# Phase 1 of a gated RG-LRU decoder block in 512-token tiles, with one product moved to GpSimd

### What is the reference?

```python
h = rmsnorm(x, norm_g)
z = h @ w_in                                   # 1024 -> 5120 columns
xa, ga, xb, gb, ma, mb = split(z, [1024, 1024, 512, 512, 1024, 1024])
xa = causal_depthwise_conv(xa, conv_w, conv_b) # 4 taps
r, i = sigmoid(block_diag(xa, w_a)), sigmoid(block_diag(xa, w_x))
log_a = -8 * r * softplus(-lam)
u = sqrt(-expm1(2 * log_a)) * (i * xa)         # root times gated input
ya = scan(exp(log_a), u) * silu(ga)            # h_t = a_t h_(t-1) + u_t
yb = scale * group_linear(multi_window_mean(xb) - xb) * silu(gb)   # windows 2, 4, 8, 16
m = sigmoid(ma) * (ya @ w_proj_lru) + sigmoid(mb) * (yb @ w_proj_pool)
x = x + m @ w_out
x = x + sigmoid(rmsnorm(x, g2) @ w_ple_gate) * (p @ w_ple_proj)
y = rmsnorm(x, final_g)
```

### Which lines change?

Tiles are 512 tokens long and there are 8 of them; a step does one chunk of 128 features over 512 tokens, so that a product is 512 columns wide and a conv tap is one operation in place of two of 256. There are 64 steps as before. The merge lags by 11 steps in place of 7, and the doubled merges of the first steps are gone. The product of gated input and root is a tensor_tensor on GpSimd, and its factor 0.5 goes into the 0.25 of ya; it stands before the window additions on even steps and after them on odd ones. The projections' weights (pl, pp) are cast into DRAM and read back step by step into three buffers; ya is double in place of triple, hT triple in place of fourfold. The first tile's root comes from squares of xT, summed on VectorE, spread by one f32 product, and formed by Ln and Exp on ScalarE. The later tiles' roots go through DRAM and a broadcast load in place of the products with a diagonal; their rows are loaded and squared in four pieces. Weights are loaded one block at a time, in the order of the steps. Phase 2 reads m in the same 256-token pieces.

```diff
 NSEQ = 2
-T = 256
+T = 512
 NT = NSEQ * SEQ // T
-NQ = 4 * NT
-MLAG = 7
-RLAG = 1
+NQ = 8 * NT
 GLAG = 3
+MLAG = 11
 LAST = NQ + MLAG
 U = 128
 NU = NSEQ * SEQ // U
...
-        w_pl = sb("w_pl_sb", [128, 8, 8, 128], BF16)
-        w_pp = sb("w_pp_sb", [128, 8, 4, 128], BF16)
-        hT = [sb("hT%d" % i, [128, 8, T], BF16) for i in range(4)]
-        ya = [sb("ya%d" % i, [128, 8, T], BF16) for i in range(3)]
-        yb = [sb("yb%d" % i, [128, 4, T], BF16) for i in range(3)]
-        tha = sb("tha", [128, 2, T], F32)
-        thb = sb("thb", [128, 2, T], F32)
-        mT = [sb("mT%d" % i, [128, 2, T], BF16) for i in range(2)]
+        wp = [sb("wp%d" % i, [128, 12, 128], BF16) for i in range(3)]
+        hT = [sb("hT%d" % i, [128, 8, T], BF16) for i in range(3)]
+        x0 = sb("x0", [128, 8, T], F32)
+        ya = [x0[:, 4 * i:4 * i + 4, :].bitcast(BF16).rearrange("p a (b t) -> p (a b) t", b=2) for i in range(2)]
+        yb = [sb("yb%d" % i, [128, 4, T], BF16) for i in range(2)]
...
+                def load_wp(n):
+
+                    if n < 8:
+                        e.wait_ge(d_scrp[n // 2], 32)
+                    if n >= 3:
+                        filled1(e, "pp", n - 3)
+                    e.dma_start(out=wp[n % 3][:], in_=scr_wp[n % 8]).then_inc(d_wp[n % 3], 16)
...
+                    if j is not None:
+                        e.wait_ge(p_rs, 2 * j)
+                        e.dma_start(out=rs_scr[j], in_=stat1[:, 1, j, :]).then_inc(d_rs, 16)
...
+                    if j is not None:
+                        if j >= 2:
+                            e.wait_ge(v_h, 8 * j)
+                        e.wait_ge(d_rs, 16 * j)
+                        e.dma_start(out=rbc[:], in_=rs_scr[j].rearrange("p b -> (p b)").partition_broadcast(128)).then_inc(d_rb, 16)
...
-                def rstd_diag(j):
-
-                    rstd(stat1[:, 0, j, :], stat1[:, 1, j, :], a_ss, 2 * j + 2, p_rs, j, 2)
-                    e.wait_ge(p_rs, 2 * j + 2)
-                    if j >= 1:
-                        filled1(e, "rb", j - 1)
-                    for h in range(2):
-                        e.tensor_scalar(out=dgr[:, h, :], in0=identf[:], scalar1=stat1[:, 1, j, h:h + 1], scalar2=None,
-                                        op0=ALU.mult).then_inc(p_dg, 1)
+                def input_of_scan(p):
+                    e.wait_ge(a_sq, p + 1)
+                    e.wait_ge(v_xi, p + 1)
+                    e.tensor_tensor(out=bx[p % 4][:], in0=bx[p % 4][:], in1=be[p % 3][:], op=ALU.mult).then_inc(p_u, 1)
...
+                    if q <= 6:
+                        load_step(q + 4)
+                    if 3 <= q <= 6:
+                        cast_proj(q - 3)
+                        load_merge(q - 3)
+                    if q == 20:
+                        e.dma_start(out=scr_wout, in_=w_out_d).then_inc(d_scrw, 16)
+                    if q == 22:
+                        e.dma_start(out=scr_wpe, in_=w_pe_d).then_inc(d_scrw, 16)
+                    if q == 24:
+                        e.dma_start(out=scr_wpg, in_=w_pg_d).then_inc(d_scrw, 16)
...
+                    if q % 2 == 0 and 0 <= p < NQ:
+                        input_of_scan(p)
...
+                        e.tensor_tensor(out=pb2[:, 1:L], in0=xbs[:, 1:L], in1=xbs[:, 0:L - 1], op=ALU.add).then_inc(p_pl, 1)
+                        if c >= 1:
+                            e.wait_ge(p_pl, n0 + 1)
+                            e.tensor_tensor(out=pb3[:, 3:L], in0=pb2[:, 3:L], in1=pb2[:, 1:L - 2], op=ALU.add).then_inc(p_pl, 1)
+                        if c >= 2:
+                            e.wait_ge(p_pl, n0 + 2)
+                            e.tensor_tensor(out=pb2[:, 7:L], in0=pb3[:, 7:L], in1=pb3[:, 3:L - 4], op=ALU.add).then_inc(p_pl, 1)
+                        if c >= 3:
                             e.wait_ge(p_pl, n0 + 3)
...
+                            e.tensor_tensor(out=pb3[:, 15:L], in0=pb2[:, 15:L], in1=pb2[:, 7:L - 8], op=ALU.add).then_inc(p_pl, 1)
...
+                    if q % 2 == 1 and 0 <= p < NQ:
+                        input_of_scan(p)
...
-                def project(what, i, w, blk, src, nk):
+                def project(what, i, w, src, nk):
 
                     bank, full = claim1(e, what, i)
-                    for c in range(2):
-                        for k in range(nk):
-                            ins = e.matmul(bank[:, c, :], lhsT=w[:, blk + c, k, :], rhs=src[:, k, :], start=(k == 0),
-                                           stop=(k == nk - 1))
+                    for k in range(nk):
+                        ins = e.matmul(bank[:], lhsT=w[:, k, :], rhs=src[:, k, :], start=(k == 0), stop=(k == nk - 1))
                     ins.then_inc(full, 1)
...
+                    if n >= 0:
+                        e.wait_ge(d_wp[n % 3], 16 * (n // 3 + 1))
+                        if n % 8 == 0:
+                            e.wait_ge(v_ya, n + 8)
+                        project("pl", n, wp[n % 3][:, 0:8], ya[n // 8 % 2], 8)
+                        if n % 8 == 0:
+                            e.wait_ge(v_yb, n // 2 + 4)
+                        project("pp", n, wp[n % 3][:, 8:12], yb[n // 8 % 2], 4)
...
+                def square_rows(i):
+
+                    e.wait_ge(d_xin, 16 * (i + 1))
+                    e.activation(out=xin[:], in_=xin[:], func=AF.Square,
+                                 accum_out=stat1[:, 0, i // 4 + 1, i % 4:i % 4 + 1]).then_inc(a_ss, 1)
...
+                def tap(q, i):
                     if i == 0:
...
+                        e.wait_ge(p_xs, q + 1)
+                        e.wait_ge(a_xs, q + 1)
+                        e.wait_ge(a_c3, q + 1)
+                    else:
+                        e.wait_ge(v_cv, 3 * q + i)
+                    y = bx[q % 4]
+                    e.scalar_tensor_tensor(out=y[:], in0=xs[q % 2][:, i:i + T], scalar=col(CW + i * 8 + q % 8), in1=y[:],
+                                           op0=ALU.mult, op1=ALU.add).then_inc(v_cv, 1)
...
                     if q < NQ:
-                        s, x, y = q % 4, xs[q % 2], bx[q % 4]
-                        e.wait_ge(p_xs, q + 1)
-                        e.wait_ge(a_xs, q + 1)
-                        for tap in range(3):
-                            for c in range(2):
-                                if tap == 0:
-                                    e.wait_ge(a_c3, 2 * q + c + 1)
-                                else:
-                                    e.wait_ge(v_cv, 6 * q + 2 * tap + c - 1)
-                                e.scalar_tensor_tensor(out=y[:, c, :], in0=x[:, c, tap:tap + T],
-                                                       scalar=col(CW + tap * 8 + 2 * s + c), in1=y[:, c, :], op0=ALU.mult,
-                                                       op1=ALU.add).then_inc(v_cv, 1)
-                    jh = (q + 2) // 4
...
-                        e.wait_ge(a_sq, p + 1)
-                        e.wait_ge(v_xi, p + 1)
-                        e.scalar_tensor_tensor(out=bx[p % 4], in0=bx[p % 4], scalar=0.5, in1=be[p % 3][:], op0=ALU.mult,
-                                               op1=ALU.mult).then_inc(v_u, 1)
...
+                        e.wait_ge(p_u, p + 1)
+                        e.wait_ge(a_a, p + 1)
+                        if p >= 16:
+                            e.wait_ge(p_ca, p - 15)
+                        e.tensor_tensor_scan(out=be[p % 3][:], data0=ba[p % 3][:], data1=bx[p % 4][:],
+                                             initial=carry[:, seq, sp:sp + 1], op0=ALU.mult, op1=ALU.add).then_inc(v_sc, 1)
```

More of the change, by code:

```diff
@@ L31, with norms, rows_at, rms_at @@
 NCST = 76
-HBA, HBX, HPSC, CH, MH, TMP = 76, 84, 92, 96, 104, 105
-def merges(q):
-    if q < MLAG + 4:
-        return []
-    if q < MLAG + 8:
-        return [q - MLAG - 4, q - MLAG]
-    return [q - MLAG] if q - MLAG < NQ else []
+HBA, HBX, HPSC, CH, MH, TMP, EP = 76, 84, 92, 96, 104, 105, 113
+ADDS = (0, 1, 3, 6, 10)
+def norms(q):
+    j, s = q // 8 + 1, q % 8
+    if j >= NT:
+        return []
+    if j == 1:
+        return [(1, k) for k in {5: (0, 1), 6: (2, 3, 4), 7: (5, 6, 7)}.get(s, ())]
+    return [(j, k) for k in {4: (0, 1), 5: (2, 3), 6: (4, 5), 7: (6, 7)}.get(s, ())]
+def rows_at(q):
+    if q < 5:
+        return q - 1 if q >= 1 else None
+    j, s = (q + 3) // 8 + 1, (q + 3) % 8
+    return 4 * (j - 1) + s if s < 4 and j < NT else None
+def rms_at(q):
+    if q == 5:
+        return 1
+    return q // 8 + 1 if q % 8 == 1 and q >= 9 and q // 8 + 1 < NT else None
 def ring1():
@@ L47, in ring1 @@
     for q in range(LAST):
+        n = q - MLAG
         names = []
-        if q % 4 == 2 and q // 4 + 1 < NT:
-            names.append(("rb", q // 4 + 1))
         if q < NQ:
             names.append(("xa", q))
-        if 0 <= q - RLAG < NQ:
-            names += [("r", q - RLAG), ("i", q - RLAG)]
+        if 0 <= q - 1 < NQ:
+            names += [("r", q - 1), ("i", q - 1)]
         if 0 <= q - GLAG < NQ:
```

(148 more changed lines are left out.)

483 lines of the change are left out of this document (186 added, 297 removed).

### Where does the old version spend its time?

The page is one execution under the profiler, slowest core; times in us unless marked ns, Lnnn a source line. Parts: engine busy times, 40 slices in busy tenths (PEclk is TensorE's granted clock), DMA queues, the critical chain, the costliest instruction groups (busy, mean ns, idle before and its releaser), DMA issues.

```text
span 1168.8 us, 27129 instructions; the slowest of 8 cores (1157.4 to 1168.8 us)
## 1 busy us (share of the span) xinstructions
PE 1059.8 (91%) x8448; PEld 823.4 (70%) x8448; DVE 923.4 (79%) x1547; ACT 763.1 (65%) x1396; POOL 374.4 (32%) x680
## 2 busy tenths in 40 slices
PE   1767889969999999999999999999997999999994
PEld 0556778858888888888888888888883444444442
DVE  1689965849898998989889898898843777777775
ACT  1788855647777878768787787876721555555553
POOL 4755511222333332233222343232201333333331
PEclk9998999979999999999999999999998999999998
DMA  9999181350211202212021220100055455555542
GB/s 195 179 192 188 47 140 48 49 108 20 84 59 42 74 20 79 63 43 74 20 73 43 64 72 26 55 24 11 15 170 207 133 172 160 163 170 171 170 153 75
DMA packets 54557, 112.54 MB, mean 96 GB/s; under 512 B 5120, under 2 KB 26752, under 8 KB 54016
## 3 DMA queue, kind: packets, MB, share of 16 engines
q1 hardware_dynamic: 41424, 89.67, 23.7%
q0 software_dynamic: 12848, 21.11, 13.0%
q10 hardware_dynamic: 144, 0.04, 0.0%
HBM read 106.73 MB, written 29.88 MB: 117 GB/s over the span
## 4 chain that ended last, share of the span: by engine, by line
PE 56%; DVE 14%; issue 12%; DMA 8%; ACT 7%; POOL 1%; DVEq 1%; ACTq 0%; POOLq 0%; SPq 0%
PE ps L542 33%; PE qs L652 9%; PE qs L638 9%; DMA xin<-x 4%; DVE hT L825 2%; PE qs L659 2%; DMA m_scr<-mT 2%; ACT bx L725 2%; DVE bx L893 2%; DVE sgb L881 2%; DMA xT<-xT 2%; DVE thb L860 1%; DVE be L914 1%; DVE bx L957 1%; PE tp L668 1%
## 5 line engine op out<-in xcount | busy, mean ns | idle before, releaser
L542 PE MATMUL ps<-hT,w_f_sb 128*128 128x256 bf16 x3072 | 379.4, 279 | 26.9 <-DVE hT L825 21.6
L542 PEld LDWEIGHTS ps<-hT,w_f_sb 128*128 128x128 bf16 x3072 | 307.3, 100 | 70.1 <-issue 28.6
L542 PE MATMUL ps<-hT,w_m_sb 128*128 128x256 bf16 x2048 | 235.8, 272 | 12.2 <-DVE sgb L881 12.2
L893 DVE SCALAR_TENSOR_TENSOR bx<-xs,cst,bx 128x256 f32<-128x256 f32 x384 | 219.3, 636 | 30.4 <-ACT bx L725 29.8
L542 PEld LDWEIGHTS ps<-hT,w_m_sb 128*128 128x128 bf16 x2048 | 198.8, 98 | 40.5 <-issue 17.7
L495 POOL TENSOR_SCALAR be<-be 128x512 f32<-128x512 f32 x64 | 62.4, 975 | 239.3 <-ACT be L755 235.4
L652 PE MATMUL qs<-w_pg_sb,x1nT 128*128 128x512 bf16 x512 | 120.9, 379 | 2.6 <-ACT x1nT L801 2.6
L638 PE MATMUL qs<-w_out_sb,mI 128*128 128x512 bf16 x512 | 117.6, 384 | 6.0 <-DMA mI<-m_scr 4.7
L542 PE MATMUL ps<-ya,w_pl_sb 128*128 128x256 bf16 x1024 | 122.2, 273 | 0.0
L404 POOL TENSOR_SCALAR stat<-stat 128x1 f32<-128x1 f32 (+1 forms) x80 | 42.6, 533 | 222.3 <-ACT x1n L806 145.6
L542 PEld LDWEIGHTS ps<-ya,w_pl_sb 128*128 128x128 bf16 x1024 | 100.2, 98 | 11.6
(11 more groups left out here) (94 smaller groups left out, 1715.9 us busy)
## 6 DMA issues: line engine op xcount, KB each, us to landing
xT<-xT SPq DMA_DIRECT2D x64, 256.0 KB, 5.1
xr<-x SPq DMA_DIRECT2D x32, 512.0 KB, 3.6
y<-xr SPq DMA_DIRECT2D x32, 512.0 KB, 2.7
xin<-x SPq DMA_DIRECT2D x31, 512.0 KB, 3.9
m_scr<-mT SPq DMA_DIRECT2D x64, 128.0 KB, 1.7
mI<-m_scr SPq DMA_DIRECT2D x16, 512.0 KB, 4.9
w_f_sb<-w_in POOLq DMA_DIRECT2D x12, 512.0 KB, 29.9
w_m_sb<-w_in POOLq DMA_DIRECT2D x8, 512.0 KB, 48.8
```

The source lines that it names most:

```text
L542: ins = e.matmul(bank[:, c, :], lhsT=w[:, blk + c, k, :], rhs=src[:, k, :], start=(k == 0), stop=(k == nk - 1))
L893: e.scalar_tensor_tensor(out=y[:, c, :], in0=x[:, c, tap:tap + T], scalar=col(CW + tap * 8 + 2 * s + c), in1=y[:, c, :], op0=ALU.mult, op1 ...
```

### How long did it take before?

| | |
|---|---|
| time, three runs | 1167.89, 1168.99, 1332.71 us; median 1168.99 us |
| the profiled execution: span of its slowest core | 1168.8 us (the eight cores 1157.4 to 1168.8 us) |
| TensorE, products | busy 1059.8 us, 91%, 8448 of them |
| VectorE | busy 923.4 us, 79% |
| ScalarE | busy 763.1 us, 65% |
| GpSimd | busy 374.4 us, 32% |
| DMA | 112.54 MB, mean 96 GB/s |

### Faster or slower?

Slower: a run takes 0.71% more time than it did.

The kernel with the change took 1177.38 us (median of 5 runs, 1175.68 to 1180.28) beside 1169.31 us before: ratio 1.0071, 95% interval 1.0049 to 1.0093. It is slower, by 0.7%, where 1130 us had been forecast. The 1332.71 us of one run before belongs to a slower state, with a lower clock on the cores of one die, and such runs are left out of every ratio. The profiled execution's span is 1178.7 us (before 1168.8 us).

A forecast was written before the change was run, and what follows sets the result against it. TensorE was taken to bound phase 1; from 1169 us, 32 us off the 64 steps and 7 us off the start, with phase 2 unchanged, gave 1130 us, range 1104 to 1162 us.

The forecast's parts named there:

- TensorE bounds the steady state: Phase 1, 600 to 760 us: TensorE is busy for 156.9 of 160 us at full granted clock, VectorE for 144.2.
- about 0.5 us of 12.35 us a step goes: Phase 1 on TensorE: halved matmuls save 0.5 us a step in overhead, f32 products and small waits; -32 us over 64 steps.
- the start nets -7 us: Start of phase 1: weights serve 8 steps in place of 4, but the pipeline is 11 steps deep; net -7 us.
- VectorE is relieved by 2.3 us of 11.1 a step: VectorE, phase 1: three taps at about 0.68 us replace six of 0.60, one product less; mostly off the path.
- GpSimd can bear the product: GpSimd, phase 1: takes about 1.08 us more per step, and was idle for two thirds of the time.
- the strongest way to the other side: Odd steps: product waits behind GpSimd's window additions, TensorE idles 1 us in each of 64 steps; 1194 us; over 2% slower 0.11.
- row loads fall beside the casts of phase 2's weights again: Phase 1's row loads still coincide with casts of phase 2's weights; counted within the start's net -7 us, not sized alone.

### Why was the prediction wrong?

(A step is the work of one chunk of 128 features over 512 tokens, of which phase 1 has 64. A merge is the last work on such a chunk, done some steps later: the products of the gates' and the two projections' weights, which give m. The root is the inverse root by which a tile's rows are scaled.)

The kernel went from 1169.3 to 1177.4 us, where 1130 us had been forecast. The main cause: the steady state gained what was forecast, and the steps before step 21 lost more than that. The change sent the second tile's inverse root through DRAM and back while the DMA engines were full of weights that nobody needed yet, and VectorE, which runs in program order, waited for it with the conv taps of step 5 behind it. The store of 2 KB took 18.8 us and the broadcast 14.9 us; VectorE sat idle for 31.8 us, TensorE for 37.3 us. With the root spread on chip the kernel took 1156.5 us in place of 1177.4. With nothing altered but the bulk loads of merge and projection weights issued three steps later, it took 1156.1 us, with the store in 5.8 us and the broadcast in 6.4. That is not the whole miss: with either repair the kernel is still some 26 us above the forecast.

- That TensorE bounds the steady state: right. From 600 to 760 us it was busy for 156.9 us before and for 159.2 us after.
- That about 0.5 us of 12.35 us a step goes, 32 us in all, in overhead per product, f32 products and small waits: right. Between steps 21 and 63 a step went from 12.34 to 11.79 us, 23.2 us in 42 steps; 0.55 x 64 = 35 us. The width itself is a small part of it. In unbroken stretches from 400 to 760 us the 256-column products start 109.15 ns apart on average, 218.3 ns for two, and the 512-column ones 215.8 ns apart, which saves 0.14 us in the 54.5 pairs of a step. The waits for sgb were 11.2 us in 40.5 steps, 0.28 us each, and do not show after; the f32 products that spread the root were about one a step at 112 ns. Together that is 0.53 us. The Trainium skill, TensorE: Matmul & The Clock Gate, section "Wait — 56ns, not 53.3ns?", gives 215.7 ns between the starts of 512-column products, of which about 2.5 ns is a fixed cost of each; the trace agrees.
- That the start nets -7 us: this is the step that failed. Up to step 21 the change lost 34.5 us: step 21 begins 10.9 us later than before the change, and four merges fewer have been done by then, which take 23.6 us at the end. The forecast also counted 0.55 us a step as gained in these 21 steps (12 us), so that its term for the start comes to about +46 us. The prediction saw the DMA engines full (share 1.06 from 60 us on) and the row loads, and then priced the new way of the root at nothing. It didn't place in time the first root that goes this way, the second tile's: its store is issued at 90.7 us, inside the full stretch, and the first scaling that needs it stands between two taps on VectorE.
- The rest of the start: the second tile's four row loads take 7.5 to 13.5 us each behind the same bulk loads, one after the other through one buffer. With them left out as well as the root, the kernel took 1144.7 us, against 1159.7 us with the rows and the first tile's root used for the second. So root and rows together are 32.7 us of the 46.
- That VectorE is relieved by 2.3 us of 11.1 a step: wrong in size. A tap was priced by another 512-wide operation, at 0.68 us, but the taps took 1.10 us on average from 400 to 760 us, and 0.95 us with the product taken off GpSimd again. VectorE is busy for 315.2 of these 360 us, 10.3 us a step, 0.8 us less than before. That cost nothing that shows: TensorE is busy for 358.3 of the same 360 us.
- That GpSimd can bear the product: right. It took 5.4 us a step from 400 to 760 us in place of 3.9, so 1.5 us more where 1.08 had been counted, but with the product back on VectorE the time was 1179.2 us against 1177.4. So the strongest way to the other side, scans held up by the product until TensorE idles 1 us a step (1194 us), was not what happened: the scans waited 20.3 us for it in all from 260 to 760 us, and TensorE had no such idle time.
- That row loads fall beside the casts of phase 2's weights again: right. A row load issued at 288.4 us took 23.0 us, and step 21 begins 25.9 us after step 20.

The clock may have added to the loss: in the stretch without products it was granted at 0.50 (110 to 125 us, the lower of the two levels, 1.2 GHz), and at 0.77 from 125 to 150 us, where the kernel before had 0.92 from 60 to 100 us and 0.89 from 100 to 150 us. The 44 products from 125 to 150 us were busy for 11.9 us, 271 ns each in place of 216, which makes some 2.4 us by this estimate. It wasn't tried by itself.

What stays open: the 13 us or so that are left of the 46 with root and rows of the second tile gone, and the 7 us that had been forecast as a gain. With them gone step 0 still begins at 35.3 us, 4.4 us later than before the change. Whether the rest is due to the merges beginning with a lag of 11 steps and no doubling was not tried.

### What carries over to other kernels?

- A small transfer on the path of an in-order engine costs what the queues in front of it cost. Before a value is sent through DRAM, look when its first use falls: here 2 KB took 18.8 us beside full engines and 5.8 us when bulk loads of no urgency were issued later. GpSimd's own issues of those loads (3.3 us for six) also stood ahead of the value.
- A change that is priced by the steady state has to be priced again for the first tile or two, with the start of each step set side by side; a shift in when later work is done (four merges here, 23.6 us) must be taken out first.
- In an engine's program order, an operation that needs a late value should not stand ahead of ones that the critical engine needs now.

### What did the runs show of the hardware?

- The landing time of a small transfer goes with the traffic: the same 256 KB broadcast landed in 3.3 to 14.9 us in one execution, the 2 KB store in 2.7 to 18.8 us. The Trainium skill, DMA: Bandwidth & Descriptors, section "Queues, rings and completion order", says that each DMA engine takes turns between the queues that have work, a packet at a time. The trace agrees in that the store was served before the bulk loads ahead of it were done (four of them took 37.7 us, median); how such turns make 18.8 us of 2 KB no run here shows. With the bulk loads issued later it was 5.8 us.
- Some of VectorE's operations with two SBUF tensor inputs take longer the busier GpSimd is: the 512-wide tap has a median of 752 ns over the whole span, but a mean of 1104 ns from 400 to 760 us, and 954 ns with the product taken off GpSimd (busy 164 us of that stretch, then 127 us); the addition of a PSUM bank to tha or thb stayed at 681 ns. Not all grow: the one that subtracts xbs from pb, both in SBUF, took 679 ns. The Trainium skill, GPSIMD Engine Reference, section "Specifications", says that GpSimd shares its SBUF interfaces with VectorE and that they contend when VectorE has two SBUF inputs; the trace agrees for the tap, and shows nothing of it for that subtraction.
- A 512-wide scan took 1.36 us (mean), and a 256-wide one 0.78 us before: joining two saves little, 0.19 us, and joining two taps of 0.57 us busy each, which gave one of 1.10 us, saves less.
- With all 8 cores at work, the profiled core held a granted clock of 1.00 through 360 us of nearly unbroken products (400 to 760 us); it had been 0.50 to 0.77 around the long wait.
